# Four places for split weights and four for raw chunks, in place of three and six

**Profiler page.** The page is one execution under the profiler, slowest core; times in us unless marked ns, Lnnn a source line. Parts: engine busy times, 40 slices in busy tenths (PEclk is TensorE's granted clock), DMA queues, the critical chain, the costliest instruction groups (busy, mean ns, idle before and its releaser), DMA issues.

```text
span 655.2 us, 8696 instructions; the slowest of 8 cores (649.6 to 655.2 us)
## 1 busy us (share of the span) xinstructions
PE 638.7 (97%) x3566; PEld 514.8 (79%) x3566; DVE 404.0 (62%) x533; ACT 284.0 (43%) x344; POOL 177.6 (27%) x88
## 2 busy tenths in 40 slices
PE   8999999999999999999999999999999998999995
PEld 7778888887878787878889999999987654555573
DVE  4785243436262626262653598966579588899884
ACT  5732121231212122121211763575386658877783
POOL 0273535266262635353532600010500000000000
PEclk9989999999999999999999999999999999999999
DMA  8623232493313131313131112354499999999940
GB/s 198 209 77 117 79 114 76 155 323 153 129 65 128 66 128 65 129 64 127 66 125 63 70 67 94 130 194 134 147 307 264 337 344 331 348 346 344 341 175 17
DMA packets 20803, 108.83 MB, mean 166 GB/s; under 512 B 3584, under 2 KB 6658, under 8 KB 8666
## 3 DMA queue, kind: packets, MB, share of 16 engines
q1 hardware_dynamic: 19836, 105.50, 48.2%
q0 software_dynamic: 640, 2.10, 1.0%
q10 hardware_dynamic: 288, 0.68, 0.4%
HBM read 107.32 MB, written 0.95 MB: 165 GB/s over the span
## 4 chain that ended last, share of the span: by engine, by line
PE 85%; DVE 8%; DMA 3%; SPq 1%; POOL 1%; ACT 1%; issue 1%; DVEq 1%; POOLq 0%
PE bank L1454 27%; PE bank L1455 26%; PE bank L1456 26%; DVE hid_lo L1048 3%; DMA raw<-w_stream 3%; DVE w_lo L981 2%; SPq L501 1%; POOL w_lo L571 1%; DVE x_up L1043 1%; DVE x_up L1038 1%; PE bank L1691 1%; PE bank L1576 1%; DVE f L1061 1%; SPq L504 0%; PE bank L1861 0%
## 5 line engine op out<-in xcount | busy, mean ns | idle before, releaser
L571 POOL TENSOR_TENSOR w_lo<-raw,w_hi 128x1024 fp32r<-128x1024 f32 x64 | 158.8, 2504 | 202.0 <-ACT w_hi L626 202.0
L1454 PE MATMUL bank<-u_hi,w_hi 128*128 128x512 f32 (+2 forms) x464 | 168.0, 362 | 2.8 <-POOL w_lo L571 2.2
L1455 PE MATMUL bank<-u_lo,w_hi 128*128 128x512 f32 (+2 forms) x464 | 166.8, 359 | 0.0
L1456 PE MATMUL bank<-u_hi,w_lo 128*128 128x512 f32 (+2 forms) x464 | 166.7, 359 | 0.0
L626 ACT ACTIVATE w_hi<-raw 128x2048 fp32r<-128x2048 f32 x34 | 65.3, 1920 | 192.4 <-PE bank L1456 123.5
L981 DVE TENSOR_TENSOR w_lo<-raw,w_hi 128x1024 fp32r<-128x1024 f32 x88 | 103.4, 1218 | 19.3 <-ACT w_hi L636 19.1
L636 ACT ACTIVATE w_hi<-raw 128x1024 fp32r<-128x1024 f32 x88 | 88.3, 1056 | 39.8 <-PE bank L1456 36.4
L1454 PEld LDWEIGHTS bank<-u_hi,w_hi 128*128 128x128 f32 x464 | 88.0, 190 | 16.9 <-POOL w_lo L571 2.6
L1455 PEld LDWEIGHTS bank<-u_lo,w_hi 128*128 128x128 f32 x464 | 88.0, 190 | 12.9 <-issue 0.2
L1456 PEld LDWEIGHTS bank<-u_hi,w_lo 128*128 128x128 f32 x464 | 88.0, 190 | 12.6
L1454 PE MATMUL bank<-hid_hi,w_hi 128*128 128x512 f32 (+1 forms) x192 | 72.1, 376 | 1.4 <-DVE f L1061 1.4
(11 more groups left out here) (257 smaller groups left out, 841.9 us busy)
## 6 DMA issues: line engine op xcount, KB each, us to landing
raw<-w_stream SPq DMA_DIRECT2D x78, 1024.0 KB, 10.4
raw_lane<-w_stream SPq DMA_DIRECT2D x5, 1024.0 KB, 14.6
raw_value<-w_stream SPq DMA_DIRECT2D x4, 1024.0 KB, 15.7
raw_late<-w_stream SPq DMA_DIRECT2D x3, 1024.0 KB, 15.5
raw_last<-w_stream SPq DMA_DIRECT2D x3, 1024.0 KB, 16.7
h<-x_t SPq DMA_DIRECT2D x3, 512.0 KB, 9.0
raw<-w_stream SPq DMA_DIRECT2D x6, 256.0 KB, 11.1
raw_once<-w_stream SPq DMA_DIRECT2D x1, 1024.0 KB, 9.5
```

What stands on the lines that cost most here:

```text
L571: done = pool.tensor_tensor(w_lo[:, i % HL, cols], w_raw(STREAM[i])[:, cols], w_hi[:, i % HL, cols].bitcast(F32), ALU.subtract)
L1454: pe.matmul(out, a_hi, x_hi, start=first, stop=False)
L1455: pe.matmul(out, a_hi, x_lo, start=False, stop=False)
L1456: return pe.matmul(out, a_lo, x_hi, start=False, stop=last)
```

**Old kernel.**

- time, median of three runs: 654.91 us (654.07 to 655.16)
- the profiled execution's own time: 656.97 us
- its span (slowest core; all cores 649.6 to 655.2): 655.2 us
- TensorE busy: 638.7 us, 97%
- VectorE busy: 404.0 us, 62%
- ScalarE busy: 284.0 us, 43%
- GpSimd busy: 177.6 us, 27%
- HBM read: 107.32 MB

**Reference program.**

```python
hp = _half_ffn(hp, *ffn1)                      # h + 0.5 * post1(SwiGLU(pre1(h)))
qa, ka, va, qb, kb, vb, ga, gb = _split_in(_rms(hp, g_mix_pre[layer]), w_in[layer])
oa, ob, bufs, pages = _prompt_mixer(qa, ka, va, qb, kb, vb, b_sb[layer])
hp = _merge(hp, oa, ob, ga, gb, *out_w)
hp = _half_ffn(hp, *ffn2)

def _merge(h, oa, ob, ga, gb, p_a, p_b, w_o, g_post):
    ya = oa.reshape(lead + (A_HEADS * D_HEAD,)).astype(h.dtype) @ p_a
    yb = ob.reshape(lead + (B_HEADS * D_HEAD,)).astype(h.dtype) @ p_b
    m = jax.nn.sigmoid(ga) * ya + jax.nn.sigmoid(gb) * yb
    return h + _rms(m @ w_o, g_post)
```

**Modification.** The raw ring has four places in place of six, the split ring four in place of three; both changes move 8 KB per partition and place, two such per split place, so that the memory is the same. The chunk with the place for a single use is qa2, no more g1. The order in which VectorE and ScalarE take chunks in the second feed-forward part stays three chunks behind (`LAG`), and SyncE's stores and small loads are placed before earlier chunks' loads. VectorE makes wo0's low part right after pb1's.

```diff
-R = 6
-HL = 3
+R = 4
+HL = 4
+LAG = 3
...
-ONCE = "g1"
+ONCE = "qa2"
...
-            loads(STREAM[4], "va0")
+            loads(STREAM[4], "ka1")
...
-            loads("va0", "g1")
+            loads("ka1", "qa2")
...
-            loads("g1", "g7")
+            loads("qa2", "g5")
...
-            load(AT["g7"])
+            load(AT["g5"])
...
-            load(AT["pa"])
+            load(AT["g6"])
...
-            load(AT["pb0"])
+            load(AT["g7"])
...
-            for n in range(AT["pb1"], len(STREAM)):
+            for n in range(AT["pa"], len(STREAM)):
...
             take_root("sum_x", root[:])
+            hi(PIECED + 1)
...
-                hi(i + HL)
+                if STREAM[i + HL] != f"d{BLK - 1}":
+                    hi(i + HL)
...
-                done = STREAM[i - HL]
+                done = STREAM[i - LAG]
...
             low("pb1")
-
+            low("wo0")
...
             add_b(0)
-            low("wo0")
             low_m(0)
...
-                done = STREAM[i - HL]
+                done = STREAM[i - LAG]
```

More of the change, by code:

```diff
@@ L131 @@
 RAW_LOADS = [RAW_AT[:n + 1].count(slot) - (slot < PIECED) for n, slot in enumerate(RAW_AT)]
-assert RAW_AT[AT[ONCE]] == 6 and RAW_AT[:AT["G1"]].count(6) == 1
+assert RAW_AT[AT[ONCE]] == 6 and RAW_AT[:AT["V3"]].count(6) == 1
 UNENDED = [c for c in TAIL if c in ("pb0", "wo0", "wo1", "wo2") or (c[0] == "g" and int(c[1:]) % 2 == 0)
```

**Forecast.** TensorE, busy 97% of the span, was taken as the bound, with only its few waits to win; gains and losses at the merge and queries summed to about 0, giving 655.1 us, between 653.0 and 658.8.

**After the run.** Slower: a run takes 7.4% more time than it did.

The changed kernel took 702.8 and 704.0 us, against 654.5 us (654.07 to 655.16) before: a ratio of 1.074 (95% interval 1.071 to 1.077), some 49 us slower. All eight cores lost: their spans are 688.2 to 702.2 us, against 649.6 to 655.2 us. The profiled execution's own time is 704.03 us, its span 702.2 us.

What follows compares the result with a forecast made beforehand.

Steps and rivals of the forecast that it cites:

- Where the change acts: The merge, 524 to 545 us, where VectorE sets the pace; ScalarE's idle 1.06 us and VectorE's 0.51 us should go.
- a small gain at the queries: Near 487 us and before the attention's queries, an earlier split may give back about 0.5 us.
- No wait of TensorE or ScalarE was for a landing: Loads land in 15.7 us median, 21.2 at most, queues nearly full 475 to 625 us; no cost counted.
- The raw ring's shorter lead: Loads run one to two chunks less ahead; the last chunk seems to have several microseconds of slack; counted as nothing.
- the danger in the second feed-forward part: Strongest way to slower: slack used up, chunks late once or twice, about 3 us each, giving 659 us.
- wo0's low part moved ahead: In the merge, ahead of the gated products: m_made about 1.2 us later net, the last wait ending about 0.7 us later.
- The wait for wo3: TensorE's last wait in the merge, 1.27 us, predicted to end about 0.7 us later.
- About 1 us gained for VectorE by a fourth split place: In the merge, waits of 1.06 us (ScalarE) and 0.51 us (VectorE) go; low(pb1) may start about 0.5 us earlier.
- TensorE's waits for low parts: Over the span, said to be only 2.2 us in all, 1.0 us of it for mt_lo.

**Why the prediction was wrong.**

Forecast was 655.1 us, no change within a range of 653.0 to 658.8; measured were 702.8 and 704.0 us.

**Where the change acts: wrong, and this is the main cause.** The prediction placed the change in the merge, with a small gain at the queries, and said that the longer split ring lets ScalarE make a chunk's high part one product earlier. In ScalarE's order the high part does stand one chunk earlier, but in the first feed-forward part the load of a chunk, up to d3, waits for the products of the chunk three before. Four ahead, ScalarE therefore stood in a high part whose load had not been issued, and the silu behind it, the activation that VectorE needs before it can go on, started late: 11.4 us late in the block traced, and 3.1 us or more in six of the first eight. VectorE waited 32.6 us for silus, its additions of the down products to their sum f came late, and TensorE, whose banks these additions empty, waited 31.6 us for them (1.4 us before) and got a granted clock of 0.79 to 0.88 around two of those waits. From the first to the ninth silu the kernel took 143.2 us in place of 106.2: 37.0 of the 47.0 us between the two spans. With the early loads' wait moved to the chunk four before, the kernel took 674.9 to 676.8 us, and half of its cores were back at 654.2 to 655.9 us; the kernel before, its rings untouched, with that wait moved one chunk the other way took 696.6 us; and with the high parts made when the old kernel made them, in the rings of four and four, it took 666.4 to 668.4 us, with 106.2 us from the first to the ninth silu.

**"No wait of TensorE or ScalarE was for a landing": wrong.** The loads that the prediction gave for it are those from 470 us on. ScalarE's waits in the kernel before, over its whole span:

```profile
ACT w_hi L626 <- DMA raw<-w_stream: 68.9, 9, 9.7
```

Nine waits of up to 9.7 us. Five of them stood right ahead of a silu, which started 0.8 to 1.8 us after its input was ready. They cost nothing, and so looked like nothing; they were a margin already spent.

**The raw ring's shorter lead counted as nothing: wrong, mis-sized.** The prediction placed the danger in the second feed-forward part, about 3 us at a time, at 659 us. That part kept its time, 103.5 us against 103.6 from the first turn of h_o (the merge's result) to the end. The cost came at the queries, 47.9 us in place of 41.1, where the forecast had put a gain of 0.5 us: the chunks of the last queries and the first gates landed late, and the high and low parts that ScalarE and VectorE make of them stand ahead of the queries in their order. With the raw ring alone changed, its single-use place and SyncE's stores moved with it, the kernel took 663.8 and 667.2 us and the queries 47.3 us on its slowest core.

**wo0's low part moved ahead: right in mechanism and near in size.** The forecast was 0.7 us lost, because m, the gated product that TensorE turns, is made later. TensorE's wait for m grew from 0.2 to 1.3 us, and the wait for the low part of the turned m shrank to 0.6 us from 1.0. With wo0's low part put back (and the early loads moved), the way from the queries to h_o was 0.5 us shorter on cores with little other delay, 60.3 in place of 60.8 us. The wait for wo3 stayed at 1.3 us.

**About 1 us gained for VectorE by a fourth split place: wrong in one half, and worth nothing to TensorE.** ScalarE's wait for wo0's place went. But the 0.51 us that VectorE stood ahead of a gated product was a wait for TensorE's product, which the profile names, and not for a place: with four places and wo0's low part put back it was 1.10 us on a quick core, and the way from the queries to h_o was within 0.1 us that of the kernel before. The prediction also read TensorE's waits for low parts as 2.2 us in all; with GpSimd's (2.2 us) and a second line of VectorE's (0.6 us) they were 5.0 us. Nothing in the outcome hung on that.

**The gates** took 3.3 us more on the slowest core. About 1.1 us of it is the moved low part (42.8 against 41.7 us up to the first turn of m, on cores with little other delay, before the 0.6 us that comes back after it). The other 2.2 us are TensorE's own: it did the same work at a lower clock, after its wait of 6.4 us for the queries. The stretch of the gates, before and then after the change (us, busy time of each engine, granted clock, DMA share, GB/s):

```profile
491.00:533.00 42.00, 41.71 (x369) 27.98 (x369) 31.91 (x63) 26.11 (x37) 0.00 (x0) 1.00 1.01 308
```

```profile
535.60:580.70 45.10, 43.84 (x369) 29.17 (x369) 33.99 (x63) 26.11 (x37) 0.00 (x0) 0.95 1.00 318
```

On a core of the changed kernel that waited less for the queries (42.5 us) the clock stayed at 1.00 and the gates took 42.8 us. With the raw ring alone changed they took 43.7 us at a clock of 0.95.

When the loads were moved earlier, four cores kept 6 to 9 us in the first part. On these four one load took 6.2 to 7.2 us to land, and 4.8 us on the other four; GpSimd's low parts then ran beside VectorE's hidden products, which took 7.1 to 8.0 us in place of 4.0, and TensorE waited 3.3 to 4.2 us for f. Why that load landed later on these cores stays open.

**What to carry to other kernels.**

When a producer is moved further ahead in an in-order engine, its input must be issued that much earlier too; check every place that paces the loads, not only the ring they land in. A wait that costs nothing today may be ending just in time: read when it ends against what stands behind it in the same engine's order. And before settling where a change of a constant acts, go through every use of it in the program, stage by stage.

**What the runs showed of the hardware.**

An instruction of VectorE that met one of GpSimd's could take about as long as that one. In the changed kernel x_up took 2.48 us and hid_hi 2.47 us beside a low part whose two halves took 5.21 us; both are 0.69 and 0.43 us alone. A product with one operand in PSUM was not touched (timelines of the changed kernel):

```profile
208.34 2.40 POOL L572 TENSOR_TENSOR w_lo<-raw,w_hi 128x1024 fp32r<-128x1024 f32 x1
...
209.42 0.69 DVE L1034 TENSOR_TENSOR sg<-bank,rinv 128x512 f32<-128x512 f32 x1 [4.75 <-PE bank L1458]
```

The Trainium skill, "SBUF — State Buffer", section "Who interferes with whom", says that VectorE and GpSimd share a pair of SBUF ports as an exclusive lock, held for a whole instruction, and that a VectorE instruction with at most one SBUF input, outside the two-port modes, doesn't contend. By that rule, the trace agrees for the two products: x_up, with two inputs in SBUF, took 2.48 us, about as long as one half of the low part (2.40 us alone), and the product out of PSUM kept its 0.69 us. hid_hi has one input in SBUF and was held all the same, which by the rule takes a two-port mode; no run here shows which mode it ran in.

TensorE's granted clock, 1.00 in the kernel before from 50 to 118 us, was 0.79 in the 24 us around its wait of 8.9 us, a mean between its two levels of 1.2 and 2.4 GHz, and 0.79 in the 15 us around a wait of 3.3 us with the loads moved earlier.

The eight cores differ in how soon a load lands, and a thin margin makes much of it: with the loads moved earlier one load took 4.8 us on four cores and 6.2 to 7.2 us on the others, and the same program 654.2 us on one core and 675.0 us on another.
